# A fused decoder block on 8 cores: fourth tile's rows transposed by TensorE in the second down product, q and k transposes issued by ScalarE

## The diff under test

The fourth tile's norm (`("n1", 3)`) comes before the first mixing norm in the order. Its rows are scaled during the second down product of the first pair, transposed there by TensorE (`transpose_rows`) and copied by ScalarE (`take_row`); SyncE no longer transposes them. The mixing norm's rows move from index 3 to index 4. In all eight tiles the DMA transposes of rotated q and k (8 a tile) stand in ScalarE's program within `projections`, and not in SyncE's; SyncE's transposes of `btok` wait for them. GpSimd requests the blocks of projection weights one `rope_q` earlier. Four loads of x are issued in the first gates rather than beside a down product.

```diff
@@ -222,7 +222,7 @@
         def down_no(p, ff, half, dh, row):
             return ffn_no(p, ff) * 32 + half * 16 + dh * 8 + row + 1
 
-        norm_order = [("n1", 0), ("n1", 1), ("n1", 2), ("nm", 0), ("n1", 3)]
+        norm_order = [("n1", 0), ("n1", 1), ("n1", 2), ("n1", 3), ("nm", 0)]
         h_order = [("b1", 0, 0), ("b1", 0, 1)]
         for p in range(last):
             norm_order += [("nm", 2 * p + 1), ("n2", 2 * p), ("n2", 2 * p + 1), ("nm", 2 * p + 2)]
@@ -234,7 +234,7 @@
         h_order += [("wo", NT - 2), ("b2", last - 1, 0), ("wo", NT - 1), ("b2", last - 1, 1),
                     ("b2", last, 0), ("b2", last, 1)]
         norm_no = {key: n for n, key in enumerate(norm_order)}
-        te_norms = [0, 1, 2, 3, norm_no["nm", 2]]
+        te_norms = [0, 1, 2, 3, 4, norm_no["nm", 2]]
 
         def te_rows(n):
             return 4 * te_norms.index(n)
@@ -486,13 +486,17 @@
                     else:
                         e.wait_ge(s_xTa, 3 + tt)
                     tr(2, tt, 2 * (tt % 2))
+                if 6 <= dh * NR + row < 10:
+                    tt = dh * NR + row - 6
+                    if tt < 2:
+                        e.wait_ge(s_act0 if tt else s_act1, NF)
+                    else:
+                        e.wait_ge(s_xTa, 5 + tt)
+                    tr(3, tt, (1, 3, 0, 2)[tt])
                 if dh == 1 and row >= 4:
                     tt = row - 4
-                    if tt == 0:
-                        e.wait_ge(s_xTa, 7)
-                    if tt >= 2:
-                        e.wait_ge(s_xTa, 6 + tt if tt == 2 else 9)
-                    tr(3, tt, (0, 1, 2, 0)[tt])
+                    e.wait_ge(s_xTa, (11, 11, 12, 13)[tt])
+                    tr(4, tt, (0, 1, 2, 0)[tt])
 
             def down_half(p, ff, half, late=False, rows=False):
                 nf = FH[half]
@@ -523,7 +527,7 @@
                 if fi == 0:
                     wait_xT(e, norm_no["nm", ti], c)
                     if ti == 0 and c < 2:
-                        e.wait_ge(s_xTa, 10 + c)
+                        e.wait_ge(s_xTa, 14 + c)
                 for half in range(2):
                     w = need("in", ti, fi * 2 + half)[:].rearrange("p (k d) -> p k d", k=4)
                     for kk in range(4):
@@ -817,9 +821,11 @@
 
             def take_row(n, tt, bank):
                 e.wait_ge(s_tr, te_rows(n) + tt + 1)
-                if n == 2:
+                if n in (2, 3):
                     e.wait_ge(s_P3, NF)
-                dest = xnT_k[:, 0:8, tt * 128:(tt + 1) * 128] if n == 2 else xmT[:, :, tt * 128:(tt + 1) * 128]
+                    dest = xnT_k[:, 8 * (n - 2):8 * (n - 1), tt * 128:(tt + 1) * 128]
+                else:
+                    dest = xmT[:, :, tt * 128:(tt + 1) * 128]
                 e.activation(out=dest, in_=psum[bank][:].bitcast(BF).rearrange("p (k t) -> p k t", k=KC),
                              func=AF.Copy).then_inc(s_xTa, 1)
 
@@ -893,11 +899,26 @@
                     e.wait_ge(s_o, n - 3)
                 e.activation(out=Rbf[:, (n + 1) % 5, :], in_=R32[:], func=AF.Copy).then_inc(s_Rbf, 1)
 
+            def transpose_qk(ti, c):
+                n = ti * 4 + c
+                if c == 0 and ti > 0:
+                    before = norm_no["n1", ti + 3] if ("n1", ti + 3) in norm_no and ti % 2 == 0 else norm_no["nm", ti]
+                    for tt in range(NTT):
+                        e.wait_ge(xT_sem[tt], 16 * dma_norms(before))
+                        e.wait_ge(bT_sem[tt], 16 * ti)
+                if c == 0 and ti > 0:
+                    e.wait_ge(s_o, ti * 4)
+                    if ti % 2 == 0 and 2 <= ti <= NT - 4:
+                        e.wait_ge(s_xnb, 4 * norm_no["n1", ti + 3] + 4)
+                e.wait_ge(s_rq, n + 1)
+                e.dma_start_transpose(out=qkT[:, c, 0, :].rearrange("p (h t) -> p h t", h=H),
+                                      in_=qrot[:, c, :]).then_inc(qkT_sem[c], 16)
+                e.wait_ge(s_rk, n + 1)
+                e.dma_start_transpose(out=qkT[:, c, 1, :].rearrange("p (h t) -> p h t", h=H),
+                                      in_=krot[:, c, :]).then_inc(qkT_sem[c], 16)
+
             def projections(ti):
                 for c in range(NTT):
-                    if ti == 0 and c == 2:
-                        for tt in range(NTT):
-                            norm1(3, tt)
                     take_q(ti, c)
                 take_v(ti, 0)
                 take_v(ti, 1)
@@ -908,13 +929,17 @@
                 take_g(ti, 2)
                 take_state(ti, 0)
                 take_g(ti, 3)
+                transpose_qk(ti, 0)
                 take_state(ti, 1)
                 take_u(ti, 0)
+                transpose_qk(ti, 1)
                 take_u(ti, 1)
                 take_state(ti, 2)
                 take_u(ti, 2)
+                transpose_qk(ti, 2)
                 take_u(ti, 3)
                 take_state(ti, 3)
+                transpose_qk(ti, 3)
 
             def output_squares(ti, c):
                 n = ti * 4 + c
@@ -1009,14 +1034,26 @@
                 r = e.activation(out=pwT[:, g, :], in_=kcos[:, g * 128:(g + 1) * 128], func=AF.Copy,
                                  scale=pscale_t[:, g:g + 1])
             r.then_inc(s_pwT, 1)
-            for tt in range(NTT):
-                take_row(2, tt, 2 * (tt % 2))
-            for tt in range(NTT):
-                norm_mix(0, tt)
-                if tt >= 2:
-                    take_row(3, tt - 2, tt - 2)
-            take_row(3, 2, 2)
-            take_row(3, 3, 0)
+            take_row(2, 0, 0)
+            take_row(2, 1, 2)
+            norm1(3, 0)
+            take_row(2, 2, 0)
+            norm1(3, 1)
+            take_row(2, 3, 2)
+            norm1(3, 2)
+            norm1(3, 3)
+            take_row(3, 0, 1)
+            take_row(3, 1, 3)
+            take_row(3, 2, 0)
+            norm_mix(0, 0)
+            take_row(3, 3, 2)
+            norm_mix(0, 1)
+            norm_mix(0, 2)
+            take_row(4, 0, 0)
+            norm_mix(0, 3)
+            take_row(4, 1, 1)
+            take_row(4, 2, 2)
+            take_row(4, 3, 0)
             for p in range(NP):
                 projections(2 * p)
                 for b, f in enumerate(blocks_of(0)):
@@ -1264,11 +1301,7 @@
                                 op=ALU.mult).then_inc(s_st, 1)
 
             def projections(ti, forms=None):
-                if ti == 0:
-                    norm1(3, 0)
                 for c in range(NTT):
-                    if ti == 0 and c < 3:
-                        norm1(3, c + 1)
                     rope_k(ti, c)
                 for c in range(NTT):
                     state(ti, c)
@@ -1392,7 +1425,10 @@
             scale1(2, 2)
             scale1(2, 3)
             e.wait_ge(c_sem, 112)
-            adds(0, 0, 1, 0)
+            for row in range(NR):
+                add_down(0, 0, 1, 0, row)
+                if 4 <= row:
+                    norm1(3, row - 4)
             for row in range(NR):
                 add_down(0, 0, 1, 1, row)
                 if 2 <= row < 6:
@@ -1589,10 +1625,12 @@
                 cast_upto(place[("in", i, 0)] + NS)
                 for c in range(NTT):
                     rope_q(i, c)
+                    if c == 0:
+                        cast_upto(place[("in", i, 2)] + NS)
                     if c == 1:
-                        cast_upto(place[("in", i, 2)] + NS)
+                        cast_upto(place[("in", i, 4)] + NS)
                     if c == 2:
-                        cast_upto(place[("in", i, 4)] + NS)
+                        cast_upto(place[("in", i, 6)] + NS)
                 forms_beside(i)
                 if i % 2 and (i // 2 < last - 1 or i == NT - 1):
                     forms_of(i // 2, 1, 0)
@@ -1657,20 +1695,10 @@
                 e.dma_start_transpose(out=xmT[:, :, tt * 128:(tt + 1) * 128],
                                       in_=xnb[:, tt, :]).then_inc(xT_sem[tt], 16)
 
-            def transpose_qk(ti, c):
-                n = ti * 4 + c
-                if c == 0 and ti > 0:
-                    e.wait_ge(s_o, ti * 4)
-                    if ti % 2 == 0 and 2 <= ti <= NT - 4:
-                        e.wait_ge(s_xnb, 4 * norm_no["n1", ti + 3] + 4)
-                e.wait_ge(s_rq, n + 1)
-                e.dma_start_transpose(out=qkT[:, c, 0, :].rearrange("p (h t) -> p h t", h=H),
-                                      in_=qrot[:, c, :]).then_inc(qkT_sem[c], 16)
-                e.wait_ge(s_rk, n + 1)
-                e.dma_start_transpose(out=qkT[:, c, 1, :].rearrange("p (h t) -> p h t", h=H),
-                                      in_=krot[:, c, :]).then_inc(qkT_sem[c], 16)
-
             def transpose_b(ti, c):
+                if c == 0:
+                    for cc in range(NTT):
+                        e.wait_ge(qkT_sem[cc], 32 * (ti + 1))
                 e.wait_ge(s_btok, 4 * (ti * 4 + c + 1))
                 e.dma_start_transpose(out=mixT[:, 4:8, c * 128:(c + 1) * 128],
```

(12 more changed lines are left out.)

## The computation

```python
# x (8, 4096, 1024) float32; D_FF = 2816, RET_HEADS = 4 of 128, RET_CHUNK = 128
def swiglu(x, w1, w3, w2):
    return (jax.nn.silu(x @ w1) * (x @ w3)) @ w2

def reference(x, ...):
    h = x
    h = h + 0.5 * swiglu(rmsnorm(h, ffn1_norm), w1, w3, w2)      # first FFN
    u = rmsnorm(h, mix_norm)
    u_pool, q, k, v, g = jnp.split(u @ w_in, [512, 1024, 1536, 2048], axis=-1)
    a = pool_mixer(u_pool, pool_w, pool_scale)    # trailing means over 2, 4, 8, 16 tokens
    b = retention(q, k, v, g, ret_norm)           # rope on q, k; chunkwise, state over chunks
    h = h + jnp.concatenate([a, b], axis=-1) @ w_out
    h = h + 0.5 * swiglu(rmsnorm(h, ffn2_norm), w1b, w3b, w2b)   # second FFN
    return rmsnorm(h, final_norm)
```

## Where the time went without the edit

| | before |
|---|---|
| median of 3 runs | 2175.47 us (2174.73 to 2268.31) |
| the profiled execution, its own time | 2178.63 us |
| its span, slowest core (8 cores: 2154.4 to 2177.1) | 2177.1 us |
| TensorE busy | 2119.3 us (97%) |
| VectorE busy | 1283.5 us (59%) |
| ScalarE busy | 946.7 us (43%) |
| GpSimd busy | 982.5 us (45%) |
| chain that ended last: TensorE; DMA | 89%; 3% |
| granted TensorE clock, slowest core | 0.994 |

### Profiler output for the unedited kernel

The page is one execution under the profiler, slowest core; times in us unless marked ns, Lnnn a source line. Parts: engine busy times, 40 slices in busy tenths (PEclk is TensorE's granted clock), DMA queues, the critical chain, the costliest instruction groups (busy, mean ns, idle before and its releaser), DMA issues.

```text
span 2177.1 us, 37013 instructions; the slowest of 8 cores (2154.4 to 2177.1 us)
## 1 busy us (share of the span) xinstructions
PE 2119.3 (97%) x10232; PEld 972.0 (45%) x10232; DVE 1283.5 (59%) x1877; ACT 946.7 (43%) x1850; POOL 982.5 (45%) x966
## 2 busy tenths in 40 slices
PE   5999979999999999999999999999999999999998
PEld 2444434444444444444444444444444444444443
DVE  6636557457673768636756367754666744764445
ACT  4405446237261645605625145631643623626243
POOL 4626356065372617406345354713705704627260
PEclk9999999999999999999999999999999999999999
DMA  8989895764675887534567678854365354353333
GB/s 185 179 199 176 166 162 116 171 165 128 147 147 117 146 217 230 170 115 117 151 154 130 144 196 199 219 143 132 90 174 136 89 168 114 107 111 97 117 100 143
DMA packets 249027, 324.75 MB, mean 149 GB/s; under 512 B 145792, under 2 KB 178688, under 8 KB 248832
## 3 DMA queue, kind: packets, MB, share of 16 engines
q1 hardware_dynamic: 225936, 268.34, 44.7%
q0 software_dynamic: 22752, 53.52, 16.8%
q10 hardware_dynamic: 144, 0.52, 0.1%
HBM read 284.60 MB, written 58.72 MB: 158 GB/s over the span
## 4 chain that ended last, share of the span: by engine, by line
PE 89%; DMA 3%; issue 2%; DVE 2%; ACT 1%; SPq 1%; POOL 1%; DVEq 0%; ACTq 0%; POOLq 0%
PE ps L401 44%; PE ps L514 27%; PE ps L531 9%; PE ps L680 5%; DMA ring<-wf 2%; PE ps L540 2%; SPq L1670 1%; DMA ident<-c_ident 1%; PE ps L395 0%; DVE h L1142 0%; PE ps L631 0%; PE ps L612 0%; PE ps L633 0%; ACT ps L836 0%; POOL ring L1561 0%
## 5 line engine op out<-in xcount | busy, mean ns | idle before, releaser
L401 PE MATMUL ps<-xnT,ring 128*128 128x512 bf16 x4936 | 1087.8, 380 | 10.9 <-ACT ps L836 4.9
L401 PEld LDWEIGHTS ps<-xnT,ring 128*128 128x128 bf16 x4936 | 478.1, 98 | 594.9 <-issue 39.1
L514 PE MATMUL ps<-ring,actT 128*128 128x512 bf16 x2816 | 615.4, 380 | 6.6 <-DMA ring<-wf 6.6
L514 PEld LDWEIGHTS ps<-ring,actT 128*128 128x128 bf16 x2816 | 275.8, 98 | 339.7 <-issue 11.2
L1217 DVE SCALAR_TENSOR_TENSOR h<-ps,h 128x512 f32<-128x512 f32 x256 | 176.9, 691 | 308.5 <-PE ps L514 308.3
L1557 POOL TENSOR_TENSOR ring<-ring 128x512 bf16<-128x512 bf16 x176 | 210.8, 1198 | 250.5 <-DMA ring<-scr 206.6
L836 ACT ACTIVATE ps<-ps 128x512 f32<-128x512 f32 x174 | 101.2, 582 | 378.5 <-PE ps L401 374.5
L1559 POOL TENSOR_TENSOR ring<-ring 128x512 bf16<-128x512 bf16 x176 | 212.6, 1208 | 107.3 <-DMA ring<-scr 99.4
L531 PE MATMUL ps<-ring,xmT 128*128 128x512 bf16 x1024 | 225.1, 379 | 2.2 <-DMA ring<-wf 2.2
L1561 POOL TENSOR_TENSOR ring<-ring 128x512 bf16<-128x512 bf16 x176 | 218.9, 1244 | 0.0
L1189 DVE TENSOR_TENSOR actT<-g,ps 128x512 bf16<-128x512 f32 x176 | 120.5, 685 | 157.8 <-ACT g L829 123.7
(11 more groups left out here) (91 smaller groups left out, 1792.8 us busy)
## 6 DMA issues: line engine op xcount, KB each, us to landing
ring<-scr SPq DMA_DIRECT2D x153, 512.0 KB, 4.4
ring<-scr SPq DMA_DIRECT2D x121, 384.0 KB, 3.4
ring<-wf POOLq DMA_DIRECT2D x47, 512.0 KB, 10.3
ring<-wg POOLq DMA_DIRECT2D x55, 384.0 KB, 7.0
scr<-ring SPq DMA_DIRECT2D x36, 512.0 KB, 8.1
scr<-ring SPq DMA_DIRECT2D x44, 384.0 KB, 6.7
h<-x SPq DMA_DIRECT2D x32, 512.0 KB, 6.7
y<-h SPq DMA_DIRECT2D x32, 512.0 KB, 5.7
```

The costliest lines, as they stand in the source:

```text
L401: r = e.matmul(out=bank[:], lhsT=w[:, k * 128:(k + 1) * 128], rhs=xnT[:, quarter, k, :], start=(first and k == 0), stop=(k == 3), skip_gro ...
L514: r = e.matmul(out=down_bank(row)[:], lhsT=actT[:, f, row * 128:(row + 1) * 128], rhs=w[:, m % 4, :], start=(f == 0), stop=(f == nf - 1))
```

## On the chip

The edit cost 2.4% of the run time.

The changed kernel takes 2226.59 us (median of 4 runs, 2225.61 to 2231.93) where the kernel before takes 2176.35 us (median of 4 runs, 2174.73 to 2268.31). The ratio is 1.0241, with a 95% interval of 1.0226 to 1.0257: 2.4% slower, with 50 us between the medians. In some executions the cores of a die show a lower granted clock, down to 0.81, and take 4% or more longer, as the one of 2268.31 us did; ratios and comparisons leave these out.

A forecast was written before the change was run, and what follows sets the result against it. The prediction took TensorE, busy for 97% of the span, to bound the kernel. It summed 2175.5 - 11 (idle time back) + 2.4 (added transposes) + 36 (stalls) = 2203 us, and forecast 2201 us, range 2166 to 2216 us.

The forecast's parts named there:

- The path: First copy of the next FFN block, eight tiles: ScalarE's transpose issues delay it, TensorE stalls about 4.5 us a tile.
- 8 x 4.5 = 36 us: Stall at that copy over eight tiles: 4.5 us each, between 3 (good overlap) and 6 (none).
- The issue on ScalarE: Ahead of that copy: if each transpose holds ScalarE's sequencer about 1.19 us, as on SyncE, eight take 9.5 us.
- The first projections: First mixing projections, 57 us with 13 idle on TensorE, 9.0 in one wait for weights: about 11 us expected back.
- 2.4 us of added transposes: Price on TensorE of the fourth tile's 32 more transposes: four groups of 0.61 us.
- the forecast's two terms: First part of the change: about 11 us back in the first mixing projections, less 2.4 us for 32 transposes.
- what a stall costs: TensorE's waits for the next FFN block's first copy: counted as 4.5 us in each tile, 36 us.
- 2203 us of its sum: Whole kernel: 2175.5 - 11 + 2.4 + 36 = 2203 us.
- a chance of 0.10: Whole kernel slower by over 2%: 0.10, against 0.89 for within 2% and 0.01 for faster by over 2%.
- The other side: Issues on ScalarE cost tenths of a microsecond or run beside activations; only the first part counts: about 2167 us.

## Looking back

### Why the prediction was wrong

The main cause of the measured slowdown is that each of the 64 DMA transposes holds ScalarE's sequencer for 1.2 us, in the stretch just ahead of the copy that TensorE needs first in the next FFN block. With those transposes alone put back on SyncE the kernel took 2168.5 us and not 2226.6 us. That is 58 us for the one part, more than the whole loss of 50 us; the rest of the change is a gain of 9 us. With activations of no use of 2.4 us in place of each pair of issues, and no DMA there, it took 2224.45 us: the time held is enough for nearly all of it.

Point by point:

- *The path.* The forecast put the loss at the first copy of a block, which in the second tile was already the last thing TensorE waited for, by 0.17 us. That was right: waits for that copy went from 4.9 to 41.5 us. It sized the stall as 8 x 4.5 = 36 us, and the measured growth is 36.6 us; single waits were 4.2 to 6.5 us, where 3 to 6 were forecast. The issue on ScalarE was expected to take as long as the 1.19 us on SyncE; it took 1.21 us for q and 1.25 us for k.
- *The first projections.* About 11 of 13 idle us were to come back, for 2.4 us of added transposes. With the q and k transposes kept on SyncE, the way from the first projection to the first scores went from 53.1 to 38.3 us, so 14.8 us came back there, 12.7 of them idle time. The median of that kernel is 9 us under the kernel before, near the 8.6 us that the forecast's two terms give, but that is in part luck: more came back than was forecast, and some 3 us were lost in other places, which no run isolated.
- *The step that failed: what a stall costs.* The sum counted a wait of TensorE only as its idle time. In this kernel a wait of 4.2 to 6.5 us is followed by matmuls at half clock: in the second tile the granted clock went from 1.00 to 0.76 in the 7 us that hold the wait and 0.81 in the next 9 us, four 128x512 matmuls behind the wait took 1.87 us and not 1.02 us, and the next 28 took 7.64 us and not 6.21 us. Over the kernel, TensorE's busy time rose by 21.9 us on the slowest core, of which 2.4 us are the new transposes: some 19.5 us are matmuls run slower (18.5 us in the mean of six cores, against the kernel with the transposes on SyncE, which does the same matmuls). With the waits filled by 18 matmuls of no use each, the granted clock went back to 0.994 to 0.999 and the time fell to 2215 us, although 31 us of work were added. So 11 to 15 of the 50 us are shown to be the clock, and up to 19.5 us are read from busy time; the forecast had nothing for them. The kernel before held a sign of it: in its first projections the mean granted clock was 0.91, and four matmuls behind the wait of 9.0 us for weights took 1.86 us. The 2203 us of its sum plus 19.5 us are 2222 us, against 2226.6 us measured; the 2201 us that were forecast lie 2 us under that sum. That term alone carries the result past the upper bound of 2216 us and past the 2% to which a chance of 0.10 was given.
- *The other side.* The forecast's strongest way to a faster kernel was that the issues hide beside activations that are still running (2167 us). They did overlap in part (an activation of 0.58 us ran at 475.44 us, within an issue from 475.12 to 476.32 us), but what stands behind an issue in the program waits for its end: ScalarE's idle times there are put down to "issue". The 2167 us are what the kernel takes with the transposes on SyncE (2168.5 us).

The Trainium skill, "DMA: Bandwidth & Descriptors", section "Issuing engines are not separate DMA queues", says that starting DMAs from several engines only saves the time on the sequencer that starts them, which is usually small beside the DMA. The traces agree on who pays, the sequencer that issues, and show that it isn't small for a transpose: 1.2 us to issue one, where the landing takes 3.8 us in the median for q and 4.0 us for k.

The Trainium skill, "TensorE: Matmul & The Clock Gate", section "HAM oscillation — how this bites in real kernels", describes kernels in which each wait of TensorE lets its clock fall, so that every next piece of work starts slow. This case's trace agrees: eight waits of 4.2 to 6.5 us, each with four matmuls behind it that took 1.86 or 1.87 us.

The rest of the 50 us, some 5 us, isn't settled by a run. The profile after has 3.5 us of waits for the recurrent state's update, which ScalarE's late copies delay, and 3.8 us more of waits for down-product weights than before (10.4 against 6.6 us); neither was isolated.

### What to carry to other kernels

Before work is moved into another engine's program, look at the stretch it is put in: if that engine's next result is already what the limiting engine waits for last, even by 0.17 us, all that is added there beyond its idle time becomes a stall. Count a DMA issue as time of its engine, by the duration that its sequencer shows, and not by the engine's busy share (43% here). And price a stall of TensorE of several microseconds above its own length: here 36.6 us more of waits for one copy came with some 19.5 us of slower matmuls.

### What the runs showed of the hardware

- A DMA transpose (128 x 512 bf16) holds ScalarE's sequencer for 1.21 to 1.25 us, as it holds SyncE's for 1.19 us, and up to 3.9 us in a crowded stretch. ScalarE's activations that stand ahead of it in the program go on and even start beside it (at 475.44 us, within the issue from 475.12 to 476.32 us); those behind it don't start.
- Waits of 4.2 to 6.5 us brought TensorE to the half clock level: in all eight tiles the four matmuls behind the wait took 1.86 to 1.87 us, and part of the next 28 ran slow too (6.60 to 8.01 us for 6.21 us). Shorter waits went both ways: behind waits of 1.60 us (kernel with half of the issues moved) and 2.42 us (kernel with filled waits) four matmuls took 1.02 us, behind one of 1.96 us (kernel with the transposes on SyncE) they took 1.51 us.
- Filling the waits with useless matmuls made the changed kernel 11 to 15 us faster, with 31 us more of work on TensorE.
